# Twenty products without a use ahead of the first chunk of x in a diffusion backbone layer

## The diff under test

A function `warm` is added to TensorE's program: products of the constant ones with the first half of the weight block `wbf[0]` into `bank(6)`, which is free at this point. Six stand between chunk 0's products and its sum of squares, fourteen between that sum and chunk 1. Nothing reads their result.

```diff
+        def warm(times):
+
+            pe.wait_ge(s_pool_const, 7)
+            for _ in range(times):
+                pe.matmul(bank(6), lhsT=ones_bf[:], rhs=wbf[0][:, 0:512], start=True, stop=True)
+
         compressed(0, 0)
         compressed(0, 1)
+        warm(6)
         sum_keys(0)
+        warm(14)
         compressed(1, 0)
         keys(0)
         compressed(1, 1)
```

## The computation

```python
shift_x, scale_x, gate_x = split(silu(c) @ w_ada + b_ada, 3)    # likewise for ctx with silu(c_ctx)
hx = x * (1 + scale_x) + shift_x        # x: 2048 x 1024 for each batch element
hc = ctx * (1 + scale_c) + shift_c      # ctx: 256 x 1024
px, pc = hx @ w_in, hc @ w_in           # parts 4, 5, 6: compressed q (256), compressed kv (128), rotary key (32)
kn, v = split(rms_norm(ckv) @ w_ukv)    # keys and values of 8 heads, context and x together
q = rms_norm(cq) @ w_uq
att = softmax(q @ k.T * 96 ** -0.5) @ v
...                                     # gates, convolution, output projections, layer norm with residual
```

## The kernel as it stood

| what | value |
| --- | --- |
| time, median of 3 runs | 721.78 us (721.73 to 722.33) |
| the profiled execution's own time | 721.9 us |
| span in the profile, slowest core (core 5) | 720.8 us |
| spans of the 8 cores | 718.4 to 720.8 us |
| TensorE products busy | 669.5 us, 93% of the span, 6879 products |
| ScalarE, VectorE, GpSimd busy | 420.3, 343.2, 150.9 us |
| DMA busy share, 10 to 90 us | 0.98 to 1.04 |

### One profiled run, no edit

The page is one execution under the profiler, slowest core; times in us unless marked ns, Lnnn a source line. Parts: engine busy times, 40 slices in busy tenths (PEclk is TensorE's granted clock), DMA queues, the critical chain, the costliest instruction groups (busy, mean ns, idle before and its releaser), DMA issues.

```text
span 720.8 us, 17813 instructions; the slowest of 8 cores (718.4 to 720.8 us)
## 1 busy us (share of the span) xinstructions
PE 669.5 (93%) x6879; PEld 303.7 (42%) x6879; DVE 343.2 (48%) x445; ACT 420.3 (58%) x506; POOL 150.9 (21%) x119
## 2 busy tenths in 40 slices
PE   2658889999999999999999999999999999999993
PEld 0123234545444445554444444444444444444441
DVE  0034724445536322426333656544445755655667
ACT  1037679999999999999997224333221321222234
POOL 1027320000002000000100443418202232232235
PEclk9999999999999999999999999999999999999998
DMA  8999930221111200000201566834501212212123
GB/s 235 331 325 325 258 103 3 60 91 61 36 41 33 89 2 3 3 2 3 64 29 31 174 228 211 252 99 133 161 30 59 88 60 88 87 60 88 64 84 145
DMA packets 21299, 76.42 MB, mean 106 GB/s; under 512 B 2401, under 2 KB 4961, under 8 KB 19042
## 3 DMA queue, kind: packets, MB, share of 16 engines
q1 hardware_dynamic: 21218, 75.28, 33.1%
HBM read 64.52 MB, written 8.39 MB: 101 GB/s over the span
## 4 chain that ended last, share of the span: by engine, by line
PE 85%; DMA 4%; ACT 3%; DVE 3%; SPq 2%; issue 2%; DVEq 0%; ACTq 0%
PE pb L856 17%; PE pb L1314 15%; PE pb L1066 13%; PE pb L874 12%; PE pb L1323 8%; PE pb L1347 7%; PE pb L913 5%; DMA xst<-x_t 4%; PE pb L604 4%; ACT pt L816 3%; PE pb L909 1%; PE pb L906 1%; SPq L381 1%; SPq L294 1%; PE pb L663 0%
## 5 line engine op out<-in xcount | busy, mean ns | idle before, releaser
L816 ACT ACTIVATE pt<-pb 128x1024 bf16<-128x1024 f32 x288 | 281.5, 1022 | 9.3 <-PE pb L856 2.6
L856 PE MATMUL pb<-qT,kT 128*32 128x512 bf16 x2304 | 178.7, 380 | 4.0 <-DVE ckvn L726 2.2
L1314 PE MATMUL pb<-hxT,wgt 128*128 128x512 bf16 x512 | 115.6, 379 | 0.0
L1066 PE MATMUL pb<-hxT,wbf 128*128 128x512 bf16 x448 | 96.9, 379 | 0.0
L874 PE MATMUL pb<-pt,vals 128*32 128x512 bf16 x1152 | 90.4, 379 | 0.0
L856 PEld LDWEIGHTS pb<-qT,kT 128*32 128x32 bf16 x2304 | 52.4, 94 | 83.5 <-issue 77.8
L1274 ACT ACTIVATE sgc<-pb 128x512 f32<-128x512 f32 x32 | 19.1, 598 | 104.9 <-PE pb L1314 98.5
L1314 PEld LDWEIGHTS pb<-hxT,wgt 128*128 128x128 bf16 x512 | 50.1, 98 | 60.4
L305 POOL CAST wbf<-wst 128x1024 bf16<-128x1024 f32 x11 | 11.6, 1081 | 276.4 <-PE pb L913 147.3
L1066 PEld LDWEIGHTS pb<-hxT,wbf 128*128 128x128 bf16 x448 | 43.8, 98 | 53.0 <-issue 0.4
L913 PE MATMUL pb<-hxT,wbf 128*32 128x512 bf16 x768 | 59.2, 379 | 0.1
(11 more groups left out here) (141 smaller groups left out, 719.2 us busy)
## 6 DMA issues: line engine op xcount, KB each, us to landing
wst<-w_blk SPq DMA_DIRECT2D x40, 512.0 KB, 5.5
wa<-w_ada SPq DMA_DIRECT2D x8, 1024.0 KB, 17.4
xst<-x_t SPq DMA_DIRECT2D x8, 1024.0 KB, 12.5
out<-rr SPq DMA_DIRECT2D x15, 512.0 KB, 2.7
wst<-x SPq DMA_DIRECT2D x12, 512.0 KB, 3.7
wst<-w_ada SPq DMA_DIRECT2D x8, 512.0 KB, 4.6
wst<-w_o SPq DMA_DIRECT2D x8, 512.0 KB, 4.5
kT<-krot SPq DMA_DIRECT2D x8, 256.0 KB, 7.2
```

The source lines that it names most:

```text
L816: act.activation(out=pt[i % 4][:], in_=Sps[(i + 1) % 2][:], func=AF.Exp, scale=SM_SCALE).then_inc(s_exp, 1)
L856: ins = pe.matmul(Sps[(i + 1) % 2][m:m + 32, j * 512:(j + 1) * 512], lhsT=kT[:, h0 + j, kt * 128 + m:kt * 128 + m + 32], rhs=qT[:, qc % 2, ...
L1066: ins = pe.matmul(out, lhsT=wbf[k % 5][:, kc * 128:(kc + 1) * 128], rhs=hxT[:, kc, n * 512:(n + 1) * 512], start=(kc == 0), stop=(kc == 7))
L1314: ins = pe.matmul(gbank(m, t), lhsT=wgt[:, 2 * i + t, kc * 128:(kc + 1) * 128], rhs=hxT[:, kc, n * 512:(n + 1) * 512], start=(kc == 0), st ...
```

## On the chip

The kernel needs nearly the same time, 0.26% more.

The changed kernel took 724.06 us (median of 15 runs), the kernel before 722.62 us in 15 runs beside it. The ratio is 1.0026, with a 95% interval of 1.0017 to 1.0035: slower, by about 1.9 us. (The medians are over all runs; the ratio leaves disturbed ones out.) The profiled execution took 724.87 us and its slowest core, core 2, 723.8 us; the cores lie between 719.0 and 723.8 us.

A forecast was written before the change was run, and what follows sets the result against it. Inputs were taken to set the pace between 44 and 90 us. Some 3 us gained by TensorE become waiting and a delay under 1 us is repaid, sum about 0: 721.8 us, between 720.8 and 722.8.

The forecast's parts named there:

- the early clock buys nothing: Third block: TensorE would arrive some 3 us earlier, but waits for GpSimd's last slices of chunk 2, ending at 62.06.
- the cost ahead of the chunk is repaid: Before chunk 1: slow products hold up the sum of squares by 2.7 us; a delay under 1 us, repaid by fast products.
- Six to eight: Likelier number of the twenty added products that run slow before chunk 1, a delay under 1 us.
- all cores would then have the clock up: Chunk 1's start: if the clock is up by 49.61 us, the first eight products save 1.7 us, the second eight 0.9.
- what follows starts from where GpSimd's slices end, as before: After chunk 2's slices: later work starts from GpSimd's end, and transfers issued by input and cast waits don't come earlier.
- core 0 of the kernel before: Example at chunk 2: its clock rose earlier, and its TensorE already waits for GpSimd at 61.10 us.
- The sum: Whole kernel: the 3 us gained become waiting and fast products repay the delay; about 0 in total.

## Looking back

### Why the prediction was wrong

The prediction was 721.8 us, no change, with a range of 720.8 to 722.8. The change made the kernel slower, 1.0026 times the time before (1.0017 to 1.0035), 724.06 against 722.62 us. By the ratio the change costs about 1.9 us; the rest of the distance to the forecast is that the kernel before itself took 722.62 us in the runs beside it, and not the 721.78 us that the prediction started from.

The cause has two parts, of about equal size as far as the runs resolve it. The first is the delivery of instructions. The twenty products are 42 instructions more, and these move the boundaries of the 16 KB packets that bring TensorE its program; a packet that meets a burst of weight transfers near 237 us then comes too late, and TensorE stands still for 0.9 to 1.2 us on four cores. Twenty tiny products at the start of the program, where TensorE idles, gave 1.0011 (1.0002 to 1.0020) without any of the change's work. With 256 instructions more, one whole packet, the loss is gone: 1.0001 (0.9990 to 1.0012). Wherever the added instructions stand and whatever they do, the wait comes behind 6075 or 6076 of TensorE's recorded instructions, and with 256 more behind 6332.

The second is the clock that TensorE loses in and behind the wait for x. The changed kernel with 214 further instructions at the start, so that the boundaries stand where they stood, has none of these waits near 240 us and still took 1.0010 (1.0001 to 1.0019). In the three traces with the whole change, the fourteen cores that lost the clock there took 6.52 us for the stage behind the wait, and the ten that kept it 5.78. Together the two make 1.0021, within the interval of the whole.

Point by point:

- That the early clock buys nothing was right. TensorE reached the second half of chunk 2 ahead of x and waited for it, 1.48 us and then 0.37 us per slice on the slowest core; GpSimd's slices still set when that block of products ends.
- That the cost ahead of the chunk is repaid was right, and the cost smaller than estimated. "Six to eight" slow products was too many: the six took 1.5 to 2.6 us, from about none slow to about all, and the fourteen behind the sum ran fast on every core (3.2 us). VectorE still released the chunk's first product on every core of the first trace, so the twenty did not hold it up. That all cores would then have the clock up was not quite right: on one of the eight it had fallen again, and the chunk's first eight products took 3.53 us.
- That what follows starts from where GpSimd's slices end, as before, is the step that failed first. TensorE, with four single products in 3 us, fell to the lower clock on six of eight cores (granted 0.57 to 0.80 between 62 and 70 us, none before). Behind the wait four key products took 1.78 us instead of 1.02 and eight products 3.62 instead of 1.89 on the slowest core. That chain does set the end: VectorE's first normalised query came 6.54 us after its inputs (GpSimd's last slice of chunk 2 and the scaled weight of the queries) on the mean of the cores, instead of 5.80. The clock was paid for ahead of x and lost again in the wait for x. The prediction took core 0 of the kernel before, which waits there with the clock at 1.00, as the case that shows this to be harmless; its two waits were 0.25 and 0.38 us, against a first wait of 0.88 to 2.30 us on the six cores that lost the clock. Sixteen more products put into the wait kept the clock at 1.00 on all eight cores.
- The sum left out a term: the twenty products are also forty-two instructions. Somewhat under half of the loss stands almost 200 us behind the change. The waits at issue, 0.9 to 1.2 us on four cores near 242 us, fall on the same product in each, in the midst of four like ones, and on this product again with the twenty products at the start. With 79 instructions added (those sixteen products included) all eight cores wait there, up to 1.9 us, and the kernel took 1.0065 times the time before, though its clock was 1.00 on every core between 62 and 70 us.

The clock's part agrees with the Trainium skill, "TensorE: Matmul & The Clock Gate", section "HAM oscillation — how this bites in real kernels": a wait for data between groups of products lets the clock fall, and the next group runs at half the rate. The trace shows such a fall, to 0.57 granted behind a wait of 1.48 us and four single products, but not on every core that waited: with first waits of 0.75 and 0.19 us two of the eight kept 1.00.

What stays open: the two parts' sizes are near what the runs resolve, and each interval is wider than its part. The products cut to 32 columns gave 1.0019, more than the 1.0011 of the same number at the start, with intervals that overlap; by the span's mean over all eight cores, in the runs behind these ratios, the two cost alike, 0.61 and 0.66 us. The two parts don't fill the first trace: there the mean span is 2.6 us longer than in the trace of before, of which the stage behind the wait makes 0.74 and the attention 0.96; 0.85 us stands ahead of that stage, where the inputs came later, and no run tells whether the change or that execution did it. With the boundaries put back the one trace shows 0.22 us in the stage behind the wait, against about 0.7 us by the ratio. That the weight transfers hold the packet back is read from the times at which both end; no run took the burst away.

### What to carry to other kernels

Ahead of buying a faster clock for the start of a stage, look at what the stage waits for next: where input sets its end, the early engine only waits longer and may lose the clock again, in front of work that counts (here on 14 of 24 cores). Instructions that do nothing of use are not free even in idle time: count them, since in a stage with dense short products they move where the next packet of the program is needed. A change of a few tenths of a per cent should be tested against the same number of instructions without the work, and against one whole packet of them.

### What the runs showed of the hardware

- TensorE's program arrives during the run, in packets of 16 KB (256 instructions of 64 bytes), about every 6.7 us in the attention. Where a packet met three blocks of weights it started up to 8.6 us after the one ahead of it in the kernel before, which did no harm, and 10.0 to 10.4 us after it on four cores of the changed kernel. There TensorE stood still for 0.9 to 1.2 us in front of a product that waited for no data, and went on 1.2 to 1.5 us after the packet's end. Longer waits, up to 1.9 us, came with 79 instructions added.
- 256 instructions more cost nothing that the runs resolve (1.0001, 0.9990 to 1.0012), 42 cost 0.11%, and 79, with 0.4 us of other work on the path, 0.65%: the cost goes by the place of the boundary, not by the number.
- TensorE's clock fell in and behind a wait that four single products broke up: granted 0.57 to 0.80 from 62 to 70 us on six cores, whose first wait was 0.88 to 2.30 us. It stayed at 1.00 on two, with first waits of 0.75 and 0.19 us. A core that lost it took 0.74 us longer for the stage behind the wait (6.52 against 5.78 us over three traces).
